# Odd mixer's tail: x tile 3's reload is moved ahead of part 2's DRAM trip in SyncE's queue

**Profile.** How to read it: one execution, slowest core, us unless ns; L and a number is a source line. 1 busy time by engine, 2 the same in 40 slices (tenths; PEclk the granted TensorE clock), 3 DMA queues, 4 the chain that set the end, 5 groups by cost and what they waited for, 6 DMA issues and landing times.

```text
span 2783.5 us, 46270 instructions; the slowest of 8 cores (2769.1 to 2783.5 us)
## 1 busy us (share of the span) xinstructions
PE 2637.7 (95%) x15779; PEld 1449.1 (52%) x15779; DVE 1281.9 (46%) x2356; ACT 764.5 (27%) x1459; POOL 260.0 (9%) x366
## 2 busy tenths in 40 slices
PE   7999999998988987999999999999999879999998
PEld 3555555545454443555555555555545535555554
DVE  4334244667657756243342623324376733424326
ACT  5110103213756574101102311010253342010113
POOL 2320210023010000000000000000001200000000
PEclk9999999999999997999999999999999989999999
DMA  6531331173031030313213032131372682031113
GB/s 153 89 67 30 71 51 26 11 79 63 21 58 25 21 43 1 57 20 58 37 21 61 9 57 45 25 49 29 74 192 61 139 133 50 16 62 35 31 31 123
DMA packets 117645, 154.85 MB, mean 56 GB/s; under 512 B 50512, under 2 KB 88816, under 8 KB 117424
## 3 DMA queue, kind: packets, MB, share of 16 engines
q0 software_dynamic: 49760, 90.14, 21.8%
q1 hardware_dynamic: 66512, 60.05, 8.2%
q10 hardware_dynamic: 1152, 1.70, 0.2%
HBM read 204.96 MB, written 35.29 MB: 86 GB/s over the span
## 4 chain that ended last, share of the span: by engine, by line
PE 84%; DVE 6%; issue 4%; DMA 3%; ACT 2%; POOL 1%; SPq 0%; DVEq 0%; ACTq 0%; POOLq 0%
PE ps L536 84%; DVE arena L1538 2%; DMA xT<-x_kept 1%; DMA yd_phases<-arena 1%; DVE arena L1322 1%; DVE xT L1375 0%; DMA xT<-xT_in 0%; DVE arena L1604 0%; POOL arena L1848 0%; DVE arena L1504 0%; ACT arena L1147 0%; DVE arena L1586 0%; DMA yT<-arena 0%; SPq L2137 0%; DVE arena L1531 0%
## 5 line engine op out<-in xcount | busy, mean ns | idle before, releaser
L536 PE MATMUL ps<-arena,poolA 128*128 128x416 bf16 (+1 forms) x8320 | 1477.1, 339 | 8.6 <-DVE arena L1322 3.3
L536 PEld LDWEIGHTS ps<-arena,poolA 128*128 128x128 bf16 x8320 | 812.8, 98 | 653.7 <-issue 25.4
L536 PE MATMUL ps<-arena,poolB 128*128 128x416 bf16 (+2 forms) x4416 | 770.8, 331 | 36.7 <-DVE xT L1761 13.4
L1357 DVE TENSOR_TENSOR arena<-ps,arena 128x416 bf16<-128x416 f32 (+1 forms) x440 | 258.7, 588 | 943.3 <-PE ps L536 943.3
L1050 ACT ACTIVATE arena<-ps 128x416 bf16<-128x416 f32 (+1 forms) x440 | 226.2, 514 | 1416.5 <-PE ps L536 1415.7
L536 PEld LDWEIGHTS ps<-arena,poolB 128*128 128x128 bf16 x4416 | 410.5, 98 | 382.0 <-issue 82.4
L1346 DVE SCALAR_TENSOR_TENSOR xT<-ps,xT 128x416 f32<-128x416 f32 (+1 forms) x640 | 376.1, 588 | 206.5 <-PE ps L536 206.4
L536 PE MATMUL ps<-arena 128*128 128x512 bf16 (+8 forms) x1410 | 265.2, 301 | 43.7 <-DVE arena L1504 13.7
L1878 POOL DMA_DIRECT2D poolA<-wgu x88 | 48.1, 547 | 1599.0 <-PE ps L536 1548.3
L536 PEld LDWEIGHTS ps<-arena 128*128 128x128 bf16 (+3 forms) x1410 | 114.7, 99 | 153.7 <-issue 119.8
L1322 DVE SCALAR_TENSOR_TENSOR arena<-xT,pv_sb,arena 128x416 bf16<-128x416 f32 (+3 forms) x280 | 172.7, 650 | 42.6 <-ACT arena L1034 40.4
(11 more groups left out here) (138 smaller groups left out, 823.7 us busy)
## 6 DMA issues: line engine op xcount, KB each, us to landing
poolA<-wgu POOLq DMA_DIRECT2D x88, 512.0 KB, 6.1
poolB<-wd POOLq DMA_DIRECT2D x88, 256.0 KB, 9.3
xT<-xT_in SPq DMA_DIRECT2D x32, 208.0 KB, 12.8
yT<-arena SPq DMA_DIRECT2D x32, 208.0 KB, 2.1
toeplitz<-arena SPq DMA_DIRECT2D x32, 160.0 KB, 5.2
poolA<-ewa POOLq DMA_DIRECT2D x10, 512.0 KB, 11.0
xT<-toeplitz SPq DMA_DIRECT2D x4, 1280.0 KB, 19.9
x_kept<-xT SPq DMA_DIRECT2D x4, 1248.0 KB, 5.6
```

Of the source, the lines that this page charges most:

```text
L536: return pe.matmul(out, lhsT=lhsT, rhs=rhs, start=start, stop=stop, skip_group_check=True)
L1357: dve.tensor_tensor(out=hT[gi % 2][:, fl, t0:t0 + m], in0=PS[2 + b][:, :m], in1=sg[b][:, :m], op=ALU.mult).then_inc(*sig("h", "h", i, f, t))
```

**Old kernel.**

| | before |
|---|---|
| time, median of 3 | 2788.56 us (2788.15 to 2789.34) |
| profiled execution, its own time | 2785.02 us |
| its span, slowest core (core 0) | 2783.5 us |
| spans of the 8 cores | 2769.1 to 2783.5 us |
| PE busy | 2637.7 us (95%) |
| DVE busy | 1281.9 us (46%) |
| ACT busy | 764.5 us (27%) |
| POOL busy | 260.0 us (9%) |
| DMA, mean over the span | 56 GB/s |

**Task.**

```python
def odd_mixer(h, w_in, ln_g, ln_b, ws, bs, dw, dw_b, cn_g, cn_b, w_out, cconv_ctx):
    z = h @ w_in
    u, vv, ga, gb = jnp.split(z, O_SPLITS, axis=-1)
    u = jax.nn.gelu(u)
    vv = layernorm(jax.nn.gelu(vv), ln_g, ln_b)
    yc = u * spatial_gate(vv, ws, bs)
    g = ga * jax.nn.sigmoid(gb)
    cd, new_cconv = causal_dwconv(g, cconv_ctx, dw)      # width 31
    yd = jax.nn.silu(layernorm(cd + dw_b, cn_g, cn_b))
    y = jnp.concatenate([yc, yd], axis=-1) @ w_out
    return y, vv, new_cconv
...
        x = x + y
        x = x + 0.5 * swiglu(rmsnorm(x, prm['ffn2_g'][l]), ...)
```

**Change tried.** x tile 3's reload is issued after x tile 2's and before part 2's trip; x tile 4's stays behind the trip. The transfers themselves are as before, as is every wait of the other engines.

```diff
             x_back(1)
             trip(1)
             x_back(2)
+            x_back(3)
             trip(2)
-            x_back(3)
             x_back(4)
```

**Outcome.** Run time stayed within half a per cent, down by 0.27%.

| | before | after |
|---|---|---|
| time, median | 2789.3 us | 2781.93 us |
| ratio, 95% interval | | 0.9973 [0.9964, 0.9982] |
| profiled execution, span of its slowest core | 2783.5 us (core 0) | 2777.8 us (core 5) |
| spans of the 8 cores | 2769.1 to 2783.5 us | 2769.2 to 2777.8 us |
| PE busy | 2637.7 us | 2637.8 us |

The kernel is faster by 0.27%, about 7.5 us (2789.3 x 0.0027). PE's busy time is unchanged: what went is idle time.

The account below looks back on a forecast made before the run. The prediction took TensorE to be bound by transfers in the odd mixer's join. It expected 8 to 12 us gained on the profiled core and took 8 for the slowest: 2780.5 us, range 2775 to 2787.

Parts of the forecast that it names:

- Tile 3 would land near 2251: Odd mixer's join: x tile 3's reload, issued about 2230.4 instead of 2259.84, lands before its use at 2255, removing TensorE's 13.44 us wait.
- The trip of part 2: Part 2 of yd going through DRAM before tile 4's projection: delayed 6 to 12 us by the 1248 KB ahead of its stores.
- 12.5 us of matmuls and 3 of norm: Path through yd to the next FFN: 2264.2 + 9 + 12.5 of tile 4's matmuls + 3 for norm = 2289.
- Tile 4 would be issued 9 us later: Path through x tile 4: issue at 2260.4 + 9, landing 10.8 to 16 later, + 7 to the FFN = 2287 to 2292.
- The stretch: Join of the odd mixer, x tiles 0 to 4 projected and added onto x: 8 to 12 us gained on this core.
- The forecast's own two paths: What sets the next FFN's start: through yd 2289, through x tile 4 2287 to 2292, against 2299.5 before.
- The strongest way to the other side: Part 2's stores lose over 20 us, held-back FFN weights meet x tile 4: 2792 us; slower by over 0.2% given 0.08.

**Why the prediction was right, and the one cause in it that was wrong.**

The forecast was 2780.5 us against 2788.6, 8 us less; measured were 7.5 us less, ratio 0.9973.

The main cause: issued ahead of part 2's trip, x tile 3 comes back before VectorE needs it, and x tile 4 no longer comes back so late that the FFN waits for it. In the kernel before, on core 0, VectorE waited for both:

```profile
2275.98 0.59 DVE L1761 TENSOR_TENSOR xT<-ps,xT 128x416 f32<-128x416 f32 x1 [21.20 <-DMA xT<-x_kept]
...
2292.56 0.57 DVE L1761 TENSOR_TENSOR xT<-ps,xT 128x400 f32<-128x400 f32 x1 [8.04 <-DMA xT<-x_kept]
```

TensorE stood still there for 13.4 us, because VectorE could not empty PSUM without tile 3, while part 2 had been ready 12.6 us earlier. On the mean of 8 cores this wait was 8.7 us, and after the change TensorE waits for tile 3 on no core. Tile 4 came next: before, the FFN's first matmul followed its landing by 7.0 to 7.1 us on seven of the eight cores. From the projection's last matmul to the FFN's first it was 9.6 us before and 6.8 after, means of 8 cores. From the end of part 2's silu to the FFN's first matmul the mean fell from 31.2 to 18.0 us. Of these 13.2 us 2.8 are for tile 4, and of the other 10.4 most are the 8.7 for tile 3.

An early tile 4 is not enough by itself. With x tile 4 moved ahead in tile 3's stead no core waited for tile 4, and yet the kernel took 2778.3 and 2784.1 us beside 2780.1 for the kernel before: core 0's VectorE waited 25.6 us for tile 3.

Point by point:

- **Tile 3 would land near 2251, ahead of its use at 2255.** It landed near 2251.1 on core 0, 18.3 us after issue. Right, though the forecast didn't say how it came to some 20 us for a load that it priced at 10.8.
- **The trip of part 2 would be 6 to 12 us later, 9 as the middle.** The mean over 8 cores was 8.5 us, on four cores of another chip 5.8. With only a sixth of the tile's bytes ahead of the trip the silu of part 2 ended 47.5 us after the issue of x tile 1's reload, as early as in the kernel before (47.1 to 49.4). The price is that of the bytes. Right, at the low end on the other chip.
- **From the end of silu to the FFN 12.5 us of matmuls and 3 of norm, 15.5 together.** Measured: 18.0 us. The matmuls took 13.02 us and started 1.7 before silu ended; from the last of them to the FFN's first it is 6.7 us, not 3. The sum is too small by 2.5 us. That it is this path that sets the start was shown by putting both tiles ahead of the trip: then no core waits for tile 4, and the part is still 17.9 us. On the slowest core of the changed kernel tile 4 still landed last and cost 1.4 us more.
- **Tile 4 would be issued 9 us later and land 10.8 to 16 us after that, since it no longer stands behind tile 3.** The number was right (13.6 us on core 0), the cause wrong. With the kernel before unchanged but for the FFN's weight loads, held until tile 3 was back, tiles 3 and 4 landed 10.2 and 12.8 us after issue on core 0 (means of 8 cores 10.7 and 13.8). In the kernel before they took 16.0 and 32.1 (means 12.4 and 27.9). The long landing was contention with 512 KB weight loads that start as soon as the trip is over. Moving tile 3 leaves half as many bytes of x to meet them. That hold alone brought ratio 0.998 [0.9968, 0.9992], against 0.9973 [0.9964, 0.9982] for the change: on the mean it took 4 to 5.6 us off the part behind silu, for no delay of the trip. The prediction named the weights only as a danger of the changed order, and didn't see that they already cost time in the old one.
- **The stretch would gain 8 to 12 us on core 0, unequally on others, 8 on the slowest.** From the issue of x tile 1's reload to the FFN's first matmul core 0 gained 12.2 us (88.4 to 76.2), the mean of 8 cores 4.7. The forecast's own two paths, 2289 and 2287 to 2292, gave 7.5 to 10.5 us against 2299.5, since the later one decides; its 12 took the earlier. The time follows the core that reaches the FFN last: that was 2299.5 us (core 0) before and 2292.5 (core 5) after, 7.0 us less. In all profiled executions compared here the time is 484 to 487 us more than that core's start of the FFN, which is why 7.5 us came out of a mean of 4.7.
- **The strongest way to the other side: stores over 20 us later, tile 4 in collision with the weights, 2792 us.** It didn't come. But there is little room: with the second tile ahead of the trip as well, the ratio is 0.9993 [0.998, 1.0007], and no gain can be measured.

What the runs leave open: why tile 4 in tile 3's place delayed the trip less (silu of part 2 ended 50.8 us after the issue of x tile 1's reload, against 53.9 and 57.9 in two profiles of the changed kernel) than tile 3 does, and how much of a core's stage is its neighbours' traffic.

**What to carry to other kernels.**

In a queue that several consumers wait on, order the transfers by when each is needed, and price every one moved forward by the delay of what it passes: here one 1248 KB load ahead of slow stores cost 6 to 9 us and paid 11 to 13, and with a second one ahead no gain was left to measure. Before a long landing is put down to the transfer ahead of it, look at what the other queues start in that stretch; holding back a prefetch that isn't urgent can bring as much as reordering. Judge such a change by its stage on every core, because the core that arrives last sets the time.

**What the runs showed of the hardware.**

The stores of part 2 move 200 KB each in pieces of 200 bytes, and they keep the DMA engines busy at a small rate. The transfers of the changed kernel's core 0 from 2250 to 2255 us:

```profile
DMA packets 982, 0.19 MB, mean 39 GB/s; under 512 B 982, under 2 KB 982, under 8 KB 982
...
q1 hardware_dynamic: 982, 0.19, 137.6%
```

The share is the sum of the packets' times, which overlap, so it can pass 100%. And core 0's stretches: time, busy times of the engines, granted clock, DMA share, GB/s.

```profile
2235.00:2240.00 5.00, 1.80 (x8) 0.66 (x7) 0.87 (x3) 3.82 (x5) 0.00 (x0) 1.00 0.97 300
...
2250.00:2255.00 5.00, 5.00 (x31) 2.69 (x28) 3.08 (x6) 3.65 (x9) 0.00 (x0) 1.00 1.38 39
```

At 982 packets in 5 us the four stores, 4096 packets, take 21 us (4096 / 982 x 5); the reloads just before them ran in a stretch of 300 GB/s. In that stretch of stores the DMA engines had no idle time in which a load put ahead could be made up; the trip was late by 5.8 and 8.5 us, somewhat less than the 10.8 us that one such load takes from issue to landing. The Trainium skill (DMA: Bandwidth & Descriptors, Specifications) gives 512 bytes as the least transfer for full rate; the two stretches agree.

The pile-up also reaches the issuing engine: the issue of one 200 KB store took 12.71 us on core 5 of the changed kernel, while two 1248 KB reloads issued ahead of it were still under way. In the kernel before, with one reload ahead, the longest such issue took 3.8 us on core 0, and 2.2 to 7.3 us over the cores.
